# Expert rows scattered by token inside the expert loop and added by VectorE, in a two-layer flow-matching backbone

**Profiler page.** The page is one execution under the profiler, slowest core; times in us unless marked ns, Lnnn a source line. Parts: engine busy times, 40 slices in busy tenths (PEclk is TensorE's granted clock), DMA queues, the critical chain, the costliest instruction groups (busy, mean ns, idle before and its releaser), DMA issues. The chain is left out here.

```text
span 1764.1 us, 19171 instructions
## 1 busy us (share of the span) xinstructions
PE 1496.2 (85%) x6919; PEld 900.9 (51%) x6927; DVE 696.2 (39%) x1328; ACT 456.6 (26%) x1012; POOL 281.9 (16%) x333
## 2 busy tenths in 40 slices
PE   3899878999999887977999917978999985999970
PEld 0565663666598784454444413425665463444430
DVE  0101376227544456554222221113654855322224
ACT  0311210134355440121222213004565010222211
POOL 1100110000344432004221031000000003222103
PEclk8999999999999999977999958988999976999995
DMA  9232502431100015275999466554002054899837
GB/s 327 93 143 96 203 1 60 143 99 48 48 14 1 1 49 191 96 274 171 370 368 361 183 132 212 190 164 123 1 2 107 37 203 154 320 368 365 312 138 177
DMA packets 109695, 279.66 MB, mean 159 GB/s; under 512 B 19424, under 2 KB 21684, under 8 KB 103340
## 3 DMA queue, kind: packets, MB, share of 16 engines
q1 hardware_dynamic: 93836, 222.16, 35.3%
q0 software_dynamic: 14528, 52.21, 10.0%
q10 hardware_dynamic: 1248, 4.19, 0.6%
HBM read 245.70 MB, written 32.84 MB: 158 GB/s over the span
## 5 line engine op out<-in xcount | busy, mean ns | idle before, releaser
L2594 PE MATMUL PS<-SLOTS,Z 128*128 128x512 f32 x576 | 258.7, 603 | 4.2 <-ACT Z L1389 4.2
L2594 PEld LDWEIGHTS PS<-SLOTS,Z 128*128 128x128 f32 x576 | 109.0, 194 | 131.3 <-issue 131.3
L2194 PE MATMUL PS<-HT,SLOTS 128*128 128x320 f32 x640 | 174.9, 434 | 0.0
L2194 PEld LDWEIGHTS PS<-HT,SLOTS 128*128 128x128 f32 x640 | 120.8, 190 | 54.9 <-issue 5.7
L2613 PE MATMUL PS<-SLOTS,Z 128*128 128x512 f32 x288 | 133.2, 606 | 8.0 <-DVE Z L1993 8.0
L2667 PE MATMUL PS<-SLOTS,HT 128*128 128x512 f32 x240 | 108.1, 608 | 9.4 <-DMA SLOTS<-in_w_qkv_odd 9.4
L2206 PE MATMUL PS<-SLOTS,HT 128*128 128x512 f32 x240 | 108.9, 615 | 7.1 <-issue 6.4
L2002 DVE TENSOR_TENSOR Z<-Z 128x1024 f32<-128x1024 f32 x36 | 44.1, 1225 | 139.9 <-ACT Z L1404 131.6
L1023 POOL TENSOR_TENSOR SMALL<-SMALL 128x1 f32<-128x1 f32 x70 | 48.5, 693 | 260.6 <-PE PS L2583 257.5
L2613 PEld LDWEIGHTS PS<-SLOTS,Z 128*128 128x128 f32 x288 | 53.3, 195 | 62.8 <-issue 55.8
L1989 DVE TENSOR_TENSOR Z<-Z,PS 128x256 f32<-128x256 f32 x36 | 15.1, 421 | 174.2 <-ACT Z L1395 174.2
(11 more groups left out here) (407 smaller groups left out, 2286.9 us busy)
## 6 DMA issues: line engine op xcount, KB each, us to landing
SLOTS<-in_w_mod SPq DMA_DIRECT2D x23, 2048.0 KB
SLOTS<-in_w_gate SPq DMA_DIRECT2D x36, 1024.0 KB
SLOTS<-in_w_up SPq DMA_DIRECT2D x36, 1024.0 KB
SLOTS<-in_w_down SPq DMA_DIRECT2D x36, 1024.0 KB
expert_rows<-Z SPq DMA_DIRECT2D x36, 512.0 KB, 6.3
SLOTS<-in_w_in_even SPq DMA_DIRECT2D x8, 2048.0 KB
SLOTS<-in_w_qkv_odd SPq DMA_DIRECT2D x3, 2048.0 KB
h_rows<-Z POOLq DMA_DIRECT2D x10, 512.0 KB, 11.0
```

Of the source, the lines that this page charges most:

```text
L2194: i = pe.matmul(b[:, 0:320], w[:, k, m * P:(m + 1) * P], HT[:, k, 320 * h:320 * h + 320], start=(k == 0), stop=(k == KT - 1))
L2594: x = pe.matmul(PS[:, 2 + u, :].rearrange("p (m c) -> p m c", m=2), XGT[:, u, k, :], w[:, :, k, :], start=(k == 0), stop=(k == KT - 1))
```

**Timings so far.**

- Time, median of 3 runs: 1762.93 us (1759.72 to 1768.48)
- Profiled execution, its own time: 1765.89 us
- Span of the trace: 1764.1 us
- TensorE busy: 1496.2 us (85%)
- VectorE busy: 696.2 us (39%)
- ScalarE busy: 456.6 us (26%)
- GpSimd busy: 281.9 us (16%)
- Moved by DMA: 279.66 MB, mean 159 GB/s

**Task.**

```python
for l in range(2):
    h = x * (1 + m[1]) + m[0]                        # modulation from c, w_mod[l]
    y = even_mixer(h) if l == 0 else attention(h @ w_qkv_odd, ...) @ w_out_odd
    x = layer_norm(alpha * x + m[2] * y, ln_g[l, 0], ln_b[l, 0])
    t = x * (1 + m[4]) + m[3]
    # group = argmax(t @ w_grp); two best of its 4 experts; weights w_sel, choices e1, e2
    y = sum(w_sel[:, c] * ((silu(t @ w_gate[e[c]]) * (t @ w_up[e[c]])) @ w_down[e[c]]) for c in (0, 1))
    x = layer_norm(alpha * x + m[5] * y, ln_g[l, 1], ln_b[l, 1])
```

**Change tried.**

**A, combining.** Behind `gather`, GpSimd issues a scatter of a finished tile (`spread`): each row goes to row token + 640 * choice of `expert_rows`, which now has 1280 rows and 128 more for the empty places. It lies five tiles behind the gather and waits until the scatter before it has landed; ScalarE waits for scatters instead of SP's stores before it refills `YE`. SP's `store_rows` are gone. When all scatters have landed, SP loads ten plain tiles (`load_rows`) into YT, and VectorE adds two to each tile of X ahead of its statistics. VectorE derives the scatter's numbers with a few more small operations in front of the loop. **B, residual.** The ten scaling operations stand inside the loop, one pair behind each of the first five tiles; the last gain and bias are loaded only for layer 1, by GpSimd. **C, start of layer 1.** Transposes and first products go tile by tile, the first weights are loaded ahead of the rows, the keys are cleared earlier, and VectorE finishes each tile's scale at once. **D, weights.** The modulation pieces come before both halves of `wout`. **E, masks** of the attention are built ahead of the rotations, in another place. **F.** `y_squares(0)` and `yb_power(0)` move within the DeltaNet scan. **G.** Each tile of `oa` waits only for the scan direction that uses its PSUM banks. **H.** A zero fill of spare rows in `expert_rows` is gone.

```diff
-    out += [(("qkv", 2), 1), (("qkv", 0), 2)] + mod("qkv2", 0) + [(("qkv", 1), 0)] + mod("qkv0", 1) + mod("qkv1", 1)[0:1]
-    out += [(("wout", 1, 0), 1)] + mod("qkv1", 2)[1:] + [(("wout", 1, 1), 2)]
+    out += [(("qkv", 2), 1), (("qkv", 0), 2)] + mod("qkv2", 0) + [(("qkv", 1), 0)] + mod("qkv0", 1) + mod("qkv1", 1)[0:1] + mod("qkv1", 2)[1:]
+    out += [(("wout", 1, 0), 1), (("wout", 1, 1), 2)]
...
-        MASKS = HTF[:, 4384:4384 + 8 * P // 2].bitcast(mybir.dt.bfloat16)
+        MASKS = SLOTS[:, 1, 4608:4608 + 8 * P // 2].bitcast(mybir.dt.bfloat16)
...
-                def store_rows(i, u):
-                    sp.wait_ge(ye_ready, i + (ETILES * l + 1))
-                    sp.dma_start(yg_dram[bass.ds(P * i, P), :], YE[:, u, :]).then_inc(ye_stored[u], 16)
...
+            def load_rows(l, count_):
+
+                sp.wait_ge(rows_spread[l], 16 * count_)
+                for t in range(TILES):
+                    for c in range(2):
+                        a = c * T + t * P
+                        sp.dma_start(YT[c][:, t, :], yg_dram[a:a + P, :]).then_inc(y_loaded[t], 16)
+
+            spread = sync_moe(0)
+
+            later = loads[loads.index(("moe", 0)) + 1:-1]
+            load(later[0])
+            load_rows(0, spread)
             load_router(1)
...
-                        pool.dma_start(yg_dram[NEXP * P:SLOTS_E, :].rearrange("(i p) c -> p i c", p=P),
...
+                    if j == 3 and n == 2:
+                        yb_power(0)
...
-                if j == 2:
-                    yb_power(0)
...
+                def spread(k, at_, u):
+
+                    n = picks_before_spread(l, at_) + 2 * (k - at_)
+                    pool.wait_ge(ye_ready, k + (ETILES * l + 1))
+                    gate(0)
+                    pool.tensor_copy(DSEL[:, u:u + 1], DEST[:, bass.ds(k, 1)]).then_inc(tok_picked, 1)
+                    pool.wait_ge(tok_picked, n + 1)
+                    if not isinstance(k, int) or k:
+                        pool.wait_ge(rows_spread[l], 16 * k)
+                    gate(1)
+                    pool.indirect_dma_start(yg_dram, bass.IndirectOffsetOnAxis(ap=DSEL[:, u:u + 1], axis=0), YE[:, u, :], None)\
+                        .then_inc(rows_spread[l], 16)
...
+                with pool.Fori(2, MAIN) as j:
                     for u in range(3):
-                        gather(3 * j + u, u)
+                        gather(3 * j + u, 6 + u, u)
+                        spread(3 * j + (u - 5), 1 + u, (u + 1) % 3)
...
-                        pool.indirect_dma_start(X[:, t, :], None, yg_dram, bass.IndirectOffsetOnAxis(ap=IDX[:, c, t:t + 1], axis=0),
-                                                compute_op=ALU.add).then_inc(yg_gathered[t], 16)
...
-                        act.wait_ge(ye_stored[u], 16 * q + 16 * rows_before(l, u))
+                    if not isinstance(i, int) or i >= 3:
+
+                        act.wait_ge(rows_spread[l], 16 * (i - 2))
...
+                        if j == 2:
+                            y_squares(0)
...
-                if j == 2:
-                    y_squares(0)
...
                     hidden(i, i % 3)
+                    if i < TILES:
+                        scaled_residual(i)
...
+                if l == 0:
+                    clear_keys()
...
-                        dve.wait_ge(yg_gathered[it], 32 * (l + 1))
+                        dve.wait_ge(y_loaded[it], 32 * (l + 1))
+                        for c in range(2):
+                            done(tt(X[:, it, :], X[:, it, :], YT[c][:, it, :], ALU.add))
                         statistics(it)
...
+            def last_updates(t):
+
+                d = bank_of[("tm", "oa", t)] // 4
+                pe.wait_ge(ml_num[d], TILES)
+                pe.wait_ge(ml_done[d], TILES)
+
+            token_major("oa", before=last_updates)
             for d in range(2):
                 pe.wait_ge(ml_done[d], TILES)
-            token_major("oa")
```

More of the change, by code:

```diff
@@ L1023, in gate, with gather @@
                     pool.tensor_tensor(tokgate[:, n:n + 1], half[:, 0:1], half[:, 0:1], ALU.mult)
-                def gather(i, u, first=False):
+                def gather(i, at_, u, first=False):
                     if not first:
@@ L1037, in pool_moe @@
                 for u in range(3):
-                    gather(u, u, True)
+                    gather(u, u, u, True)
                 pool.wait_ge(routed, l + 1)
                 count_ = pool.value_load(NG[0:1, 0:1], min_val=NEXP, max_val=ETILES)
-                with pool.Fori(1, MAIN) as j:
+                for i in range(3, 6):
+                    gather(i, i, i % 3)
+                spread(0, 0, 0)
+                with pool.Fori(2, MAIN) as j:
                     for u in range(3):
-                        gather(3 * j + u, u)
+                        gather(3 * j + u, 6 + u, u)
+                        spread(3 * j + (u - 5), 1 + u, (u + 1) % 3)
@@ L1060, in pool_moe @@
-                for c in range(2):
-                    for t in range(TILES):
-                        if c:
-                            pool.wait_ge(yg_gathered[t], 32 * l + 16)
-                        pool.indirect_dma_start(X[:, t, :], None, yg_dram, bass.IndirectOffsetOnAxis(ap=IDX[:, c, t:t + 1], axis=0),
-                                                compute_op=ALU.add).then_inc(yg_gathered[t], 16)
+                        k = 3 * j + (NEXP + v - 2)
+                        with pool.If(k < count_):
+                            spread(k, NEXP + v - 2, (NEXP + v - 2) % 3)
@@ new lines, in pool_moe @@
+                        with pool.Else():
+                            pool.wait_ge(tok_picked, 6 * j + picks_before_spread(l, NEXP + v - 2))
+                            pool.sem_inc(tok_picked, 1)
+                for k in (ETILES - 2, ETILES - 1):
+                    with pool.If(count_ > k):
+                        spread(k, k, k % 3)
+                    with pool.Else():
+                        pool.wait_ge(tok_picked, picks_before_spread(l, k))
+                        pool.sem_inc(tok_picked, 1)
@@ L1066, in pool_moe @@
+                pool.wait_ge(rows_spread[l], 16 * count_)
                 roots(2 * l + 1)
@@ L1080, in _ @@
                 .then_inc(pool_stored, 16)
-            pool.wait_ge(pool_stored, 48)
+            pool.wait_ge(pool_stored, 32)
             pool.wait_ge(unit_out, unit_no[("kT", TILES, 1)] + 1)
@@ L2199, in feature_major, with token_major @@
                         first()
-            def token_major(name, first=None):
+            def token_major(name, first=None, before=None):
                 w, s = weights(("in", name))
                 for t in range(TILES):
+                    if before is not None:
+                        before(t)
                     b = begin(("tm", name, t))
@@ L2657, in _ @@
             pe.wait_ge(ye2_ready, ETILES)
-            for t in range(TILES - 1):
-                pe.wait_ge(ln_scaled, t + 1)
-                transposes_of_x(1, t)
             def qkv_product(n, t):
```

160 lines of the change are left out of this document (75 added, 85 removed).

**Outcome.** Change in run time: -2.8%.

The changed kernel takes 1715.67 us (median of 4 runs, 1712.98 to 1717.92) against 1763.12 (4 runs): a ratio of 0.9722, with an interval of 0.9698 to 0.9746. 1714 was forecast, with a range of 1697 to 1738. The profiled execution took 1714.09 us, with a span of 1712.2.

The account below looks back on a forecast made before the run. The prediction took TensorE to bound the expert loops, with gains only in its gaps outside them. Seven terms summed to 48.5 us, taking the profiled 1765.9 to 1717.4, or 1714 beside the median; range 1697 to 1738.

Parts of the forecast that it names:

- term 1: Delta stage: moving tile 0's squares and power removes TensorE's idle wait near 580 us; 7.0 us, bounds 5 to 7.
- term 2: Gate projection's first tile: waiting for the forward direction alone saves 5.5 us, bounds 3 to 5.5.
- Term 3: Front of both expert loops: moving residual operations away speeds GpSimd's first gather; 2.2 us net, bounds -0.9 to 3.
- Term 4: First expert loop to layer 1's first qkv block: block ends at R + 82, not R + 97.1; 15 us, bounds 2 to 20.
- term 5: Third qkv block: modulation piece no longer queued behind output weights, so wait and slow piece go; 12.3 us, bounds 6 to 13.
- Term 6: Attention masks: built ahead of the rotations, they hide in VectorE's wait for the first product; 1.5 us.
- Term 7: Kernel end: rows arrive earlier and VectorE's work of 35 us sets the end, at R + 47.6; 5.0 us, bounds 0 to 8.
- rival (b): Layer 1's start gains only 2 us: rows come slowly or TensorE stands for scales and pieces; 1727 us, chance 0.17.
- Rival (a): Expert loop: scatter landing bounds it and makes the kernel slower, from a landing of 11.9 us; about 1790 us, chance 0.05.

Follow-up runs that it names:

- e6: Changed kernel with the ten residual operations put back in front of each expert loop; 1718.91 us, ratio 0.9742 against the kernel before.
- e8: Changed kernel with the router's small loads behind layer 1's starting weights and the first modulation piece ahead of the second qkv block's weights; 1700.59 us, ratio 0.9675.
- e4: Changed kernel unaltered, run again for comparison and a second trace; 1712.14 us, ratio 0.9708 against the kernel before.

**Why the prediction was right, term by term.**

| Term | forecast, us | in the traces, us |
|---|---|---|
| 1 delta stage | 7.0 | 7.9 |
| 2 gate projection | 5.5 | 5.6, and 1.8 behind it |
| 3 front of both loops | 2.2 | 0.9 + 0.9 |
| 4 start of layer 1 | 15 | 97.1 - 81.8 = 15.3 |
| 5, 6 third block, masks | 13.8 | 106.6 - 91.6 = 15.0 |
| 7 end | 5.0 | 52.6 - 48.1 = 4.5 |
| nowhere forecast | 0 | -3.2 in output product and router of layer 0, +2.7 in those of layer 1 |
| sum | 48.5 | 51.4 |

Terms 1 and 2 are differences of the same instruction's start in both traces: 618.97 to 603.56 less 542.36 to 534.83, and 269.98 to 264.26 less the 0.16 by which they differed before (the 1.8 are the further gain by 542.36). Terms 5 and 6 are the stretch from the end of the first block to the attention's first product (1223.62 before, 1179.94 after). The 0.5 that are missing to 51.9 lie scattered. The two that were nowhere forecast are TensorE's clock and cancel by luck. In the view by windows (TensorE's busy time comes first, its granted clock third from the end) the output product and the router of layer 0, before and after:

```profile
679.60:783.10 103.50, 98.26 (x374) 50.85 (x374) 53.12 (x93) 15.76 (x34) 9.96 (x17) 0.93 0.58 221
```

```profile
664.20:770.90 106.70, 101.47 (x374) 53.42 (x374) 53.14 (x93) 15.88 (x34) 9.91 (x17) 0.90 0.59 223
```

The same 374 instructions took 3.2 us more, at a mean clock of 0.90 instead of 0.93. In layer 1 it is the other way round: 90.6 us at 0.92 before, 87.9 at 0.95 after.

**Terms 1, 2, 5: idle time that one instruction ends.** All three were read as a wait with a single cause, and each edit alone, put into the kernel before, removed it (F, G, D). The bounds of a few us for later waits that could take some back were not needed. Where the gains differ from the terms, they are larger, by 1 to 4 us, and in terms 1 and 2 they lie above the upper bounds of 7 and 5.5. A part of that is TensorE's pace behind the wait, which these two terms had left out and term 5 had counted: in the pages, the group of products that term 2's wait holds up (240 matmuls) took 108.9 us before and 105.9 after, and the granted clock behind the wait was 0.70 before (270 to 276 us) and 1.00 after (264 to 271). Behind term 1's wait it was 0.67 (580.9 to 586.0) and 1.00 (572.6 to 577.7). The rest was not settled.

**Term 3: right, but its parts don't add.** The forecast took 2.0 off and 0.9 back for new small operations. Between the two programs the traces agree with both: from GpSimd's copy to the end of its gather 800.35 to 803.92 before and 789.20 to 790.89 after, 1.9 less; VectorE reaches the copy 1.5 us after its first small operation instead of 0.5. But the undone part B costs 3.0 per layer, neither the 1.9 of the traces nor the 1 that run e6 expected, since behind the new operations GpSimd's copy no longer starts ahead of VectorE (run e6). So the new operations alone would have cost 2.1 (a wait of 9.73 instead of 7.64), and what either part is worth depends on the other. The Trainium skill (SBUF — State Buffer, SBUF: two separate sides) says that whichever starts first keeps the shared port pair for its whole instruction, and the row of the copy (1.24 us, beside an operation of 1.22 us) agrees. By that rule the forecast had named 3.7 as an estimate, beside 3.0 measured; before, one of the three instructions had started first and escaped.

**Term 4: the sum right, its middle wrong.** The chain of the rows came as worked out: landing (the lone scatter at the end took 3.4, as assumed), loads, adds, statistics, transposes at R + 21 (R + 19 forecast) and the first product at R + 28 (R + 27). The piece was put at R + 38 and came at R + 41. The bytes ahead of it moved faster than the 0.37 MB per us that was assumed (395 to 415 GB/s), but the router's small loads took SP 13.8 us and not some 3, and left the DMA engines nearly idle for 4.5. So rival (b), that TensorE stands for scales and pieces, was half true: it stood 3.9 for a piece and 3.3 and 1.9 for two scales, and of the order tile by tile almost nothing was left. The forecast hit R + 82 all the same, by luck: behind the late piece three tiles' transposes took 0.9 to 1.0 us each and not the 1.94 of a row behind a wait, and of the 2.7 put aside for scales 1.9 were waited. With the small loads and the piece reordered (run e8) the program reaches R + 76.

**Term 6.** A wait of 1.9 stays in front of the attention, for ScalarE; 1.7 of 3.6 went, as forecast.

**Term 7.** VectorE's chain of 35 us is the end, from R + 9.6 (R + 9.3 forecast) to R + 45.1.

**Rival (a), the scatter.** It landed in 8.3 us where under 8 was named as the sign, so the price was set too low; its point of decision, 11.9, was not reached, and even with two scatters a tile the loop held. Whether VectorE's operations have a part in the 8.3 was not tested. The rival's own sum is wrong as it stands: 55 to 75 us lost, less the 48 gained, from 1763 is 1770 to 1790 at a landing of 12, and not 1720 to 1740; at 14 it would be some 1825. The time given with its chance, about 1790, and the forecast do not rest on that slip.

**What to carry to other kernels.**

A wait with one cause, read from the row that ends it and the order of the queue it stands in, can be forecast to a few microseconds, here always too low, and its edit put into the program alone gives about what it shows or more. An edit that gives one engine its work earlier pays only as far as the next thing in that engine's row is also early: here the first product came 24 us earlier and the block it opens only 15, until the small loads that blocked the queue of the weights were moved, and then the same order was worth some 7 us at its place. A rate read in a stretch that something else bounds is a demand, not a limit: to learn whether it is one, add traffic (here an eighth) and see whether the stretch grows.

**What the runs showed of the chip that was not expected.**

The same code differs by some us from one trace to the next, and in the loop, where two traces of the same program can be laid side by side, the clock is why. Behind the sixteen tiles that are always run, in the first loop, the changed program's first trace and its second (run e4) show in the timeline:

```profile
984.63 6.68 PE L2653 MATMUL PS<-SLOTS,Z 128*128 128x512 f32 x8 [2.86 <-DVE Z L2014]
```

```profile
982.97 3.70 PE L2653 MATMUL PS<-SLOTS,Z 128*128 128x512 f32 x8 [2.86 <-DVE Z L2014]
```

Both down products follow the same wait of 2.86 us; one takes 6.68 us and the other 3.70. The view by windows of both stretches from there to R (TensorE's granted clock stands behind the busy times):

```profile
984.00:1007.00 23.00, 18.62 (x42) 8.31 (x42) 6.26 (x8) 4.00 (x7) 4.13 (x10) 0.86 0.12 49
```

```profile
983.00:1002.00 19.00, 15.60 (x42) 7.19 (x42) 5.59 (x6) 4.00 (x7) 3.51 (x7) 1.00 0.15 58
```

The clock was 0.86 of full speed on the mean in the first, so part of it was at the lower of the two levels (1.2 and 2.4 GHz), and 1.00 in the second; ahead of the wait both stood at 1.00. So the first loop took 209.1 us in one trace and 205.9 in the other, in the twelve experiments and the two kernels between 205.1 and 209.4; the stretch from the start of the attention to the second loop, which the edits hardly touch, between 250.5 and 258.8. In the two traces of the changed program it took 253.4 and 258.2, at a mean clock of 0.89 and 0.88; the clock is only the likeliest cause there. So a difference of less than about 4 us in a loop of a single trace, or 8 around the attention, says nothing by itself, unless the rows show the wait that makes it; else the ratios of several runs have to say it.

Scatters of 128 rows of 4 KB landed in 3.4 us when alone and in 8.3 in the loop, and two at a time in 7.4 and 7.8 with 396 to 419 GB/s on the way. Four strided loads of 16 KB each held SP's queue for 13.78 us behind ten loads of rows, where they took 2.60 in the kernel before, with the rows ahead of them landed. What makes the difference was not tested.
